# The down projection in plain fp32 on two 64-column tiles of the matmul array

## The diff under test

The down projection now takes its weights as they were loaded and multiplies in plain fp32. The 64 tokens are the stationary side, 64 columns wide; the two halves of the output features are two matmuls that write different halves of the partitions of one bank, and so use different halves of the array's columns.

```diff
-        gg, ggs = put("gg", [P, 2, OWN]), put("ggs", [P, UPC, 2, OWN], F32R)
+        gg = put("gg", [P, UPC, OWN])
...
-        dh = at("dh", [P, DRING, KT * P], F32R, X)
-        dsum = at("dsum", [P, 2, 512], F32, TT)
+        dsum = at("dsum", [P, 512], F32, TT)
...
-        spans += [(X + 4 * K * i, free3) for i in range(DRING, (H_END - X) // (4 * K))]
+        spans += [(X + 4 * K * i, free3) for i in range((H_END - X) // (4 * K))]
...
-            for k in DN_POOL:
-                down_rest(g, N, k, d_lo_g)
...
-                for k in {7: [0, 1], 8: [2, 3, 4], 9: [5, 6, 7]}.get(b, []):
-                    down_hi(k)
-            for k in range(DRING, UPC):
-                down_hi(k)
             a.wait_ge(dn_mm, 1)
-            A.activation(dsum[:, 0], psum(5), ACT.Copy).then_inc(dsum_ok, 1)
+            A.activation(dsum[0:OWN], psum(5)[0:OWN], ACT.Copy).then_inc(dsum_ok, 1)
...
             for k in range(UPC):
-                low = rests[place[INDEX[f"DN{k}"]][0]]
-                pe.wait_ge(*((d_lo_g, DN_POOL.index(k) + 1) if k in DN_POOL else
-                             (d_lo_v, 1 + sum(i not in DN_POOL for i in range(k)))))
+                w = unit(f"DN{k}")[:].rearrange("p a b -> p (a b)")
                 if k % 2 == 0:
                     pe.wait_ge(gg_ok, k // 2 + 1)
                 for h in range(2):
-                    cols = slice(512 * h, 512 * h + 512)
-                    for part, w in enumerate((dh[:, k % DRING], low)):
-                        ins = M.matmul(psum(5 + h), ggs[:, k].rearrange("p a b -> p (a b)"), w[:, cols],
-                                       start=(k == 0 and part == 0), stop=(k == UPC - 1 and part == 1))
+                    ins = M.matmul(psum(5)[OWN * h:OWN * h + OWN], gg[:, k], w[:, 512 * h:512 * h + 512],
+                                   start=(k == 0), stop=(k == UPC - 1))
...
-                    ins = M.matmul(quarter(3 + h, o)[:, 0:OWN], dsum[:, h, P * o:P * o + P], c("fold"),
-                                   start=True, stop=True)
+                    ins = M.transpose(quarter(3 + h, o)[:, 0:OWN], dsum[tok, P * o:P * o + P], c("fold", tok))
...
             def gated(b):
                 v.wait_ge(sl_ok, b + 1)
-                own.inc(V.tensor_tensor(gg[:], sl[:, b % 2], cv[:, b % 2, 1:4:2], ALU.mult))
-                hi, rest = (ggs[:, 2 * b:2 * b + 2, i] for i in range(2))
-                tt(hi, sl[:, b % 2], cv[:, b % 2, 1:4:2], ALU.mult)
-                V.tensor_tensor(rest, gg[:], hi.bitcast(F32), ALU.subtract).then_inc(gg_ok, 1)
+                V.tensor_tensor(gg[:, 2 * b:2 * b + 2], sl[:, b % 2], cv[:, b % 2, 1:4:2], ALU.mult).then_inc(gg_ok, 1)
...
-            for k in range(UPC):
-                if k not in DN_POOL:
-                    down_rest(v, V, k, d_lo_v)
-            v.wait_ge(dn_mm, 2)
-            v.wait_ge(dsum_ok, 1)
-            V.tensor_copy(dsum[:, 1], psum(6)).then_inc(dsum_ok, 1)
+            v.wait_ge(dn_mm, 1)
+            V.tensor_copy(dsum[OWN:], psum(5)[OWN:]).then_inc(dsum_ok2, 1)
```

More of the change, by code:

```diff
@@ L80 @@
 WRING = 3
-DRING = 8
-DN_POOL = [k for k in range(UPC) if k < DRING or k % 3 == 1]
 GATE_BANK = [2, 3, 4, 3]
@@ L287, in build @@
         spans += [(H + 32 * K - 4 * K * (i + 1), free2) for i in range((H + 32 * K - H_END) // (4 * K))]
-        spans += [(X + 4 * K * i, free3) for i in range(DRING, (H_END - X) // (4 * K))]
+        spans += [(X + 4 * K * i, free3) for i in range((H_END - X) // (4 * K))]
         slots = [at(f"w{i}", [P, KT, P], F32, offset) for i, (offset, _) in enumerate(spans)]
-        rests = [at(f"wr{i}", [P, KT * P], F32R, offset) for i, (offset, _) in enumerate(spans)]
         free = [f for _, f in spans]
@@ L307, in build @@
         w_in = [sem(f"w_in{i}") for i in range(len(slots))]
-        d_hi, d_lo_v, d_lo_g, dn_mm, dsum_ok, fold_mm = (sem(n) for n in (
-            "d_hi", "d_lo_v", "d_lo_g", "dn_mm", "dsum_ok", "fold_mm"))
+        dn_mm, dsum_ok, dsum_ok2, fold_mm = (sem(n) for n in ("dn_mm", "dsum_ok", "dsum_ok2", "fold_mm"))
         w_hi, w_lo, w_done = sem("w_hi"), sem("w_lo"), sem("w_done")
@@ L352, in own_inputs @@
             return [vown[:, i].rearrange("p i (q t) -> p (i q) t", q=4) for i in range(2)]
[L354 to L359, removed]
         block = ctx.enter_context(nc.Block())
@@ L671, in _ @@
             A.activation(nt[:, 1], nt[:, 0], ACT.Sqrt).then_inc(sd2_ok, 1)
[L673 to L681, removed]
             for b in range(UPC // 2):
@@ L1026, in _ @@
                 for h in range(2):
-                    cols = slice(512 * h, 512 * h + 512)
-                    for part, w in enumerate((dh[:, k % DRING], low)):
-                        ins = M.matmul(psum(5 + h), ggs[:, k].rearrange("p a b -> p (a b)"), w[:, cols],
-                                       start=(k == 0 and part == 0), stop=(k == UPC - 1 and part == 1))
[L1031 to L1034, removed]
+                    ins = M.matmul(psum(5)[OWN * h:OWN * h + OWN], gg[:, k], w[:, 512 * h:512 * h + 512],
+                                   start=(k == 0), stop=(k == UPC - 1))
+                ins.then_inc(w_done if k < UPC - 1 else dn_mm, 1)
             for h in range(2):
-                pe.wait_ge(dsum_ok, h + 1)
+                tok = slice(OWN * h, OWN * h + OWN)
+                pe.wait_ge((dsum_ok, dsum_ok2)[h], 1)
                 for o in range(4):
-                    ins = M.matmul(quarter(3 + h, o)[:, 0:OWN], dsum[:, h, P * o:P * o + P], c("fold"),
-                                   start=True, stop=True)
+                    ins = M.transpose(quarter(3 + h, o)[:, 0:OWN], dsum[tok, P * o:P * o + P], c("fold", tok))
                 ins.then_inc(fold_mm, 1)
```

## The computation

```python
h2 = rmsnorm(x, norm_ffn[l])
up = causal_dwconv(h2 @ w_up[l], conv_w[l], conv_b[l])
gate, val = jnp.split(up, 2, axis=-1)
x = x + (jax.nn.silu(gate) * val) @ w_down[l]
...
return rmsnorm(x, norm_final)
```

## Baseline

| what | value |
|---|---|
| timed runs, median (lowest to highest) | 388.13 us (387.34 to 388.43) |
| profiled execution: span of the slowest core | 398.9 us |
| profiled execution: span of the shortest core, core 2 | 383.1 us |
| profiled execution: its own whole time | not recorded; the page gives spans only |
| PE busy on the slowest core | 348.5 us, 87% |
| DVE, ACT, POOL busy on it | 254.3, 100.8, 135.0 us |
| weight traffic on it | 122 loads of 512 KB |

### Profiler output for the unedited kernel

How to read it: one execution, slowest core, us unless ns; L and a number is a source line. 1 busy time by engine, 2 the same in 40 slices (tenths; PEclk the granted TensorE clock), 3 DMA queues, 4 the chain that set the end, 5 groups by cost and what they waited for, 6 DMA issues and landing times.

```text
span 398.9 us, 5818 instructions; the slowest of 8 cores (383.1 to 398.9 us)
## 1 busy us (share of the span) xinstructions
PE 348.5 (87%) x2321; PEld 298.7 (75%) x2321; DVE 254.3 (64%) x505; ACT 100.8 (25%) x170; POOL 135.0 (34%) x126
## 2 busy tenths in 40 slices
PE   0789999999849899979978999999999999985582
PEld 0468888989849757745645799999999999963361
DVE  0875988994999965792579111112653645799956
ACT  3861061125002363230312221000100002336701
POOL 0723110058888999440043000000000004665900
PEclk9979999999987767855885888888899999998987
DMA  8994454896749703300310125997779988898000
GB/s 208 345 307 138 159 212 173 143 264 199 237 116 297 273 2 105 105 2 0 105 53 2 54 58 161 308 328 246 231 260 285 317 290 306 275 305 276 0 0 27
DMA packets 23934, 71.51 MB, mean 179 GB/s; under 512 B 6411, under 2 KB 6795, under 8 KB 23779
## 3 DMA queue, kind: packets, MB, share of 16 engines
q1 hardware_dynamic: 18432, 66.33, 51.9%
q10 hardware_dynamic: 5475, 4.81, 4.9%
HBM read 69.82 MB, written 1.31 MB: 178 GB/s over the span
## 4 chain that ended last, share of the span: by engine, by line
PE 58%; DVE 19%; POOL 14%; DMA 3%; ACT 3%; issue 2%; ACTq 0%; DVEq 0%; POOLq 0%
PE bank L1000 23%; PE bank L730 11%; POOL otab L390 4%; POOL tmpp L390 4%; PE bank L702 4%; PE bank L703 3%; PE bank L704 3%; DVE wr L358 3%; PE bank L921 3%; PE bank L913 2%; PE bank L1029 2%; DVE hl L1084 2%; POOL wr L358 2%; DMA late<-in_late 2%; PE bank L750 2%
## 5 line engine op out<-in xcount | busy, mean ns | idle before, releaser
L1000 PE MATMUL bank<-h,w 128*128 128x128 f32 x704 | 82.8, 283 | 0.3 <-DVE h L1491 0.3
L1000 PEld LDWEIGHTS bank<-h,w 128*128 128x128 f32 x704 | 82.3, 199 | 0.5 <-DVE h L1491 0.5
L358 POOL TENSOR_TENSOR wr<-w,dh 128x1024 fp32r<-128x1024 f32 x12 | 32.8, 2760 | 133.0 <-ACT dh L681 133.0
L730 PEld LDWEIGHTS bank<-hn,w 128*128 128x128 f32 x320 | 42.7, 214 | 1.6 <-issue 0.7
L730 PE MATMUL bank<-hn,w 128*128 128x128 f32 x320 | 43.3, 298 | 0.0
L702 PE MATMUL bank<-hh,wh 128*128 128x512 f32 x64 | 28.6, 446 | 14.3 <-DVE wl L1077 12.3
L1029 PE MATMUL bank<-dh,ggs 128*128 128x512 f32 x44 | 20.2, 459 | 11.0 <-DVE wr L358 8.3
L702 PEld LDWEIGHTS bank<-hh,wh 128*128 128x128 f32 x64 | 13.3, 208 | 19.0 <-DVE wl L1077 12.3
L703 PE MATMUL bank<-hl,wh 128*128 128x512 f32 x64 | 27.1, 423 | 0.0
L704 PE MATMUL bank<-hh,wl 128*128 128x512 f32 x64 | 26.9, 420 | 0.0
L913 PE MATMUL bank<-diag,prob 88*128 88x88 f32 x96 | 17.4, 347 | 6.6 <-DVE diag L1430 6.6
(11 more groups left out here) (273 smaller groups left out, 656.2 us busy)
## 6 DMA issues: line engine op xcount, KB each, us to landing
w<-in_wst SPq DMA_DIRECT2D x122, 512.0 KB, 5.7
x<-in_xT SPq DMA_DIRECT2D x4, 512.0 KB, 10.2
pre<-in_pre ACTq DMA_DIRECT2D x1, 1546.0 KB, 13.9
u_scr<-uraw ACTq DMA_DIRECT2D x4, 256.0 KB, 2.4
uin<-u_scr ACTq DMA_DIRECT2D x8, 110.0 KB, 7.8
mask<-in_mask ACTq DMA_DIRECT2D x1, 528.0 KB
cst<-in_cst ACTq DMA_DIRECT2D x1, 359.5 KB, 7.8
rt<-in_pos ACTq DMA_DIRECT2D x1, 256.0 KB, 17.3
```

The source lines that it names most:

```text
L358: N.tensor_tensor(rests[s][:], slots[s][:].rearrange("p a b -> p (a b)"), dh[:, k % DRING].bitcast(F32), ALU.subtract).then_inc(ready, 1)
L730: ins = M.matmul(out, w[:, first + k], x_[:, step * k + at:step * k + at + P], start=(k == 0), stop=(k == n - 1))
L1000: ins = M.matmul(out, w[:, k], x_[:, NQ * k:NQ * k + P], start=(k == 0), stop=(k == KT - 1))
```

## Timing with the edit

Change in run time: -4.4%.

The changed kernel takes 370.98 us (median of 4 runs, 370.72 to 371.79), the kernel before, timed beside it, 387.91 (4 runs, 387.34 to 388.43): a ratio of 0.956 (0.953 to 0.959), 17 us less.

A forecast was written before the change was run, and what follows sets the result against it. The prediction took weight preparation on DVE and POOL to bound the down projection. The stage, 37.85 to 20.1 us, gives 17.75, the end 0.3: 18.05 off the median 388.1 is 370.1, range 367.5 to 375.5.

The forecast's parts named there:

- The price of a pass: New down projection: each of 88 passes costs 0.215 + 0.0066 = 0.2216 us, 19.5 us together, stage 20.1.
- I take this as a fixed price of an issue: Down projection: the 0.0066 us a pass that line 791 pays above half was carried unchanged to 512 columns.
- The up projection agrees: Up projection: its 0.110 us per 128-column pass was read as confirming about 0.43 us for a lone 512-column pass.
- the share rival (24.7): Down projection: line 791's overlap factor 1.56 holds for 512 columns, stage 24.7 us, time 374.7; chance 0.12.
- The rival of 382.2: Down projection: weight loads exposed, 0.138 us before each of 88 passes, 12.1 us more, time 382.2; chance 0.04.
- The end: From last matmul to DVE's reduction: 3.2 us instead of 3.51, a gain of 0.3, between 0.7 and a loss of 0.2.
- I work on core 2 and take its gain off the median: Whole kernel: core 2's gain of 18.05 us was subtracted from the median 388.1; 5.0 us around its span left out.
- The price of nothing: Weight loads in the faster down projection: they arrive in time and cost nothing, even if the eight new slots fill none.
- 1.1 us at the least: Weights without new slots: last bytes by 352.0, last unit needed at 353.1, so a cover of 1.1 us.
- Turns: Down projection: the two tiles take turns, stage 38.0 instead of 37.85, time 388.0, no change; chance 0.03.
- emptying: Down projection: PE empties between tiles, 44 matmuls of 1.02 us are 44.9, time 394.9; chance 0.03 together with low clock.
- low clock: Down projection: clock stays at 1.2 GHz, pairs take 39.6 us in all, time 389.6; chance 0.03 together with emptying.

The follow-up runs named there:

- (2): The changed kernel with both output halves computed on the same 64-column tile, into two banks: ratio 1.001 (0.999 to 1.004), stage 37.98 us.
- (3): The kernel before without its weight subtractions, the rounded part multiplied twice, so the same 88 passes: 371.74 us in one run, stage 20.78 us.
- (5): The changed kernel with its down projection matmuls cut from 512 columns to 128 (ratio 0.954) or 64 (ratio 0.968).
- (7): The changed kernel with the output and up projection also on two 64-column tiles, 66 columns moved: 367.98, 368.08 and 370.89 us, ratio 0.950.
- (6): The changed kernel with 66 instead of 128 columns moved in the output and up projection, no tiles: 370.61 to 373.01 us, ratio 0.955.
- (1): The kernel before, unchanged, profiled once more for all its cores: 388.75 us, slowest span 387.0, down projection 35.38 to 37.88 us by core.
- (4): The changed kernel without its eight new weight slots, 15 instead of 23: 369.97 to 370.82 us, ratio 0.954.
- (8): The changed kernel with half of the output and up projection on two 64-column tiles, 66 columns moved throughout: 363.75 and 364.26 us, ratio 0.933.

## Review

### Why the prediction came out

370.1 was forecast and 370.98 measured; 18.05 us of gain against 17 (16.0 to 18.2 by the interval). The mechanism is the one forecast: two column tiles side by side (2), the preparation as the old bound (3), loads hidden, clock full, nothing late. But terms were mis-sized, in opposite directions: the new stage was put 1.0 us too long, and the old one, read on one core, 0.85 too long. That the number came out within 1 us is in part luck.

**The price of a pass.** It was put at 0.215 + 0.0066. Measured is a pair of 0.429, 0.2145 a pass, and with 128 columns 1.3 ns more for each. The step that failed is "I take this as a fixed price of an issue". The 0.0297 of line 791 is neither that nor a share. Its pair of 55 columns takes 0.0594 (58 or 59 ns in the raw starts, and 100 once), and pairs of 64 and 66 columns take 0.058 in experiments 5 and 7: from 66 columns down the step no longer falls with the columns. The rate of issue does not set it, as line 970 starts a pass each 0.020; the two loads of 64 columns fit, as they take about half of what a load of 128 takes (6). So with 55 columns the pass is bounded by its load. The row of the busy loads, 1.90 of 1.90 us, does not tell this by itself: the loads are as busy with 128 columns (5), where the columns bound the pass. In the same way "The up projection agrees" was no second witness for 0.43, since its 0.110 is the step of the load and stays with 66 columns (6).

The stage is 19.10 us, not 20.1. Of that 1.0, the price is 88 x 0.007 = 0.6. The rest is a slip in the sum: 88 x 0.2216 = 19.5 is where the step of the last pass ends, not where the pass starts, and it outlasts that by 0.16 and not by 0.59, so the sum gives 19.7. The lower bound, 0.215, was the right value, and the share rival (24.7) fell with the price: both read a load bound as something that the matmul pays. The Trainium skill (TensorE: Matmul & The Clock Gate, Part 3, its span model) has one matmul plus about 4 ns for each further tile. The trace has 7 ns between the two starts of a pair, and a pair each 0.429 us, which is what a single pass takes in experiment 2.

**The loads.** By a rule of the Trainium skill (the same page and part) a load runs beside a matmul only in another row group. The trace differs here as in line 921: 88 loads of 137 ns inside passes that use the same rows (result), and even with the same columns (2). The same part of the Trainium skill also lets a load be pulled ahead if it goes to the background weight buffer; the trace would fit that, and no run here shows whether it is so. The rival of 382.2 falls.

**The end.** 3.02 us, not 3.2: eight transposes are one record each and 0.64 us together. Gain 0.5 instead of 0.3.

**The seam.** The prediction had nothing for the change from whole-array passes to tiles. The first pass of the stage starts 0.20 us after the last of the up projection, where it was 0.03, and from the start of the output projection to the stage are 95.0 us on every core, where it was 94.8 (1): 0.17 lost.

**The core.** Stage and end alone would make the gain 18.75 + 0.5 = 19.2 on core 2. But core 2's 37.85 was a long case. The mean stage of 37.0 gives 17.9 + 0.5, less 0.17 for the seam, 18.2 for a mean core. The spans show about that: the mean over cores is 384.7 in 24 runs of before and 366.2 in seven of experiments 4 and 6, whose stage is the changed kernel's (18.4 less; in the changed kernel's own four it is 365.9). The slowest core gains less, 387.0 to 369.0 in the medians of the same runs. Before, a late start and a long stage did not meet on one core: in experiment 1 cores 0, 3 and 6 start the stage last (338.8 to 339.2), and their stages of 35.4 to 37.0 are among the shortest. After, all stages are 19.10 and the latest start decides alone (core 7 begins its output projection at 245.0, the others at 238.9 to 241.8). So the step "I work on core 2 and take its gain off the median" failed as well: it took one core's stage for the slowest core's, and the 5.0 us "around its span" are 1.8. The 17 of the result and this 18.0 agree within the interval of the result (16.0 to 18.2); what remains of the difference is not settled.

**The weights.** The price of nothing was right, the cover of "1.1 us at the least" was not: without the slots it is 0.2 to 0.5 us on five cores and nothing on three (4). Its need was put at the matmul's start, where the load's start, one step earlier, counts, and each core has its own end of the transfers. With the slots DMA ends at 344, as said "nearer 345".

**The tokens and the up projection.** No wait of PE on the gate, 0.11 a pass as before: right. **The slower rivals.** Turns, emptying and low clock are each excluded by the starts and by PEclk 1.00; experiment 2 shows what turns give, a median of 388.9.

### What to carry to other kernels

Where two outputs of 64 stationary columns share their moving length, put them on different column tiles: at 512 columns the second is free, and splitting fp32 weights to save passes is then not needed. Before a rate is taken from a line of short matmuls, compare two moving lengths: if the step is the same for both, it is the load's and says nothing of long passes. That the loads are busy all the time does not show it. And a stage's length should be read on all cores, with its clock, before it is subtracted from a median.

### What the runs showed of the hardware that was not expected

- With 66 or 128 moving columns, a whole-array fp32 pass steps at 0.11 us, the load's step (6); as two passes on tiles of 64 columns, with 66 moving, it steps at 0.058 (7). Going from one to the other costs 0.15 to 0.2 us each time (8).
- Code can be the bound: under weight traffic of 336 GB/s a block of 128 short matmuls with their loads came each 6.75 us, and PE stood still for 3 of them (7). With little other traffic, 25 GB/s, blocks each 3.5 to 4 us were in time (5). The queue of instruction loads on the page and "issue" in the waits are the two places that show it.
- In experiment 7, whose up projection comes in bursts of tile pairs, six cores went to a granted clock of 0.81, while two stayed at 1.00, and none went there in the profile of the changed kernel. The Trainium skill (TensorE: Matmul & The Clock Gate, Part 1) names a current limiter that grants 13/16, which is this number, to a whole die; here cores 4 and 5 of a die were at 0.81 and cores 6 and 7 of the same die were not. Which property of experiment 7 calls it, no run here tells.
